# Biases and the last norm's weights: one row by DMA, spread over partitions by GpSimd

## What was changed

The GLU bias, the q/k bias, the two rows of gate biases and the last norm's weights are each loaded onto partition 0 alone, and a GpSimd partition broadcast copies the row to the partitions that need it. The q/k bias is issued at chunk 1 instead of chunk 10. The readers wait for the new semaphore bias_spread, and the two semaphores of the rope factors become one.

```diff
--- before.py
+++ after.py
@@ -417,6 +417,7 @@
         attn_par_loaded = sem("attn_par_loaded")
         bglu_loaded = sem("bglu_loaded")
         bqk_loaded = sem("bqk_loaded")
+        bias_spread = sem("bias_spread")
         bgate_loaded = sem("bgate_loaded")
         xres_loaded = sem("xres_loaded")
         gfin_loaded = sem("gfin_loaded")
@@ -439,7 +440,6 @@
         k_ms_ready = sem("k_ms_ready")
         k_rstd_ready = sem("k_rstd_ready")
         k_normed = sem("k_normed")
-        k_rope_gained = sem("k_rope_gained")
         k_roped = sem("k_roped")
         k_turned = sem("k_turned")
         kt_stored = sem("kt_stored")
@@ -567,8 +567,7 @@
                 if t >= 2:
                     sp.wait_ge(x_squared, t - 1)
                 if t == 1:
-                    sp.wait_ge(k_rope_gained, 4)
-                    sp.wait_ge(rope_gained, 4)
+                    sp.wait_ge(rope_gained, 8)
                 sp.dma_start(x_tok[t % 2][:, :], x_all[P * t:P * t + P, :]).then_inc(xtok_loaded[t], 16)
 
             for c, (kind, n, q) in enumerate(ORDER):
@@ -596,7 +595,7 @@
                 load(down_chunk(ROUNDS - 1) + n, w_down[n, ROUNDS - 1])
 
             sp.wait_ge(chunk_used, FIN_C + 1)
-            sp.dma_start(g_fin[0:OWN, :], g_final.partition_broadcast(OWN)).then_inc(gfin_loaded, 16)
+            sp.dma_start(g_fin[0:1, :], g_final.partition_broadcast(1)).then_inc(gfin_loaded, 16)
 
             for n, ready, count in ((0, y_left_ready, 1), (2, y_right_ready, 1), (1, y_left_ready, 2),
                                     (3, y_right_ready, 2)):
@@ -643,12 +642,18 @@
             pool.wait_ge(meansq_ready, 1)
             root(x_rstd[0:LOC, TT:TT + 1], x_ms[0:LOC, TT:TT + 1]).then_inc(rstd_ready, 1)
 
+            pool.wait_ge(bglu_loaded, 16)
+            both_halves = glu[:, :, :].rearrange("p two n -> p (two n)")
+            pool.partition_broadcast(both_halves[0:LOC, :], both_halves[0:1, :], channels=LOC).then_inc(bias_spread, 1)
+            pool.wait_ge(bqk_loaded, 16)
+            pool.partition_broadcast(b_qk[:, :], b_qk[0:1, :], channels=P).then_inc(bias_spread, 1)
+
             pool.wait_ge(attn_par_loaded, 16 * 4)
             k_gain = qkg[:, 1, :].rearrange("p (j two) -> p two j", two=2)
             for n, (angle, which) in enumerate(((0, 0), (1, 1), (1, 0), (0, 1))):
                 pool.tensor_tensor(rope_k[:, n, :, :], rope_cs[:, angle, :, :],
                                    k_gain[:, which, :].unsqueeze(1).to_broadcast([P, TT, HALF]),
-                                   ALU.mult).then_inc(k_rope_gained, 1)
+                                   ALU.mult).then_inc(rope_gained, 1)
             gain = qkg[0:MIX, 0, :].rearrange("p (j two) -> p two j", two=2)
             for n, (angle, which) in enumerate(((0, 0), (1, 1), (1, 0), (0, 1))):
                 pool.tensor_tensor(rope_q[0:MIX, n, :], rope_lc[0:MIX, angle, :], gain[:, which, :],
@@ -658,6 +663,9 @@
             root(x_rstd[:, 0:TT], x_ms[:, 0:TT]).then_inc(rstd_ready, 1)
             pool.wait_ge(k_ms_ready, 1)
             root(k_rstd[:, :], k_ms[:, :]).then_inc(k_rstd_ready, 1)
+            for w in range(2):
+                pool.wait_ge(bgate_loaded, 16 * 2)
+                pool.partition_broadcast(gates[w][0:MIX, :], gates[w][0:1, :], channels=MIX).then_inc(bias_spread, 1)
             pool.wait_ge(q_ms_ready, 1)
             root(q_rstd[0:MIX, :], q_ms[0:MIX, :]).then_inc(q_rstd_ready, 1)
 
@@ -678,6 +686,8 @@
 
 
             pool.wait_ge(gfin_loaded, 16)
+            pool.partition_broadcast(g_fin[0:OWN, :], g_fin[0:1, :], channels=OWN).then_inc(bias_spread, 1)
+            pool.wait_ge(bias_spread, 5)
             for n in range(2):
                 pool.wait_ge(y_added, n + 1)
                 pool.tensor_tensor(x_g[0:OWN, n, :], x_res[0:OWN, block_cols(n)], g_fin[0:OWN, block_cols(n)],
@@ -855,20 +865,19 @@
                     loc_squares()
                     load_params()
                 if i == 1:
-                    act.dma_start(glu[0:LOC, :, :].rearrange("p two n -> p (two n)"),
-                                  b_in[U_G * WIDE:GATE_G * WIDE].partition_broadcast(LOC)).then_inc(bglu_loaded, 16)
+                    act.dma_start(glu[0:1, :, :].rearrange("p two n -> p (two n)"),
+                                  b_in[U_G * WIDE:GATE_G * WIDE].partition_broadcast(1)).then_inc(bglu_loaded, 16)
+                    act.dma_start(b_qk[0:1, :], b_in[0:V_G * WIDE].partition_broadcast(1)).then_inc(bqk_loaded, 16)
                 if i in KV_AT:
                     kv_highs(KV_AT.index(i))
                 if i in X_SQUARE_AT:
                     x_square(X_SQUARE_AT.index(i))
-                if i == 10:
-                    act.dma_start(b_qk[:, :], b_in[0:V_G * WIDE].partition_broadcast(P)).then_inc(bqk_loaded, 16)
                 if i == GATE_LOAD_AT:
 
                     act.wait_ge(chunk_used, C_OF["v", 0, 0] + 1)
                     for w in range(2):
-                        act.dma_start(gates[w][0:MIX, :], b_in[GATE_G * WIDE + D * w:GATE_G * WIDE + D * w + D]
-                                      .partition_broadcast(MIX)).then_inc(bgate_loaded, 16)
+                        act.dma_start(gates[w][0:1, :], b_in[GATE_G * WIDE + D * w:GATE_G * WIDE + D * w + D]
+                                      .partition_broadcast(1)).then_inc(bgate_loaded, 16)
                 if i in K_SQUARE_AT:
                     k_squares(K_SQUARE_AT.index(i))
                 if i == K_NORM_AT:
@@ -1075,7 +1084,7 @@
                 part = block_cols(n // 2)
                 dve.wait_ge(chunk_used, end_of("glu", n))
                 if n == 0:
-                    dve.wait_ge(bglu_loaded, 16)
+                    dve.wait_ge(bias_spread, 1)
                     dve.wait_ge(rstd_ready, 1)
                 both = glu[0:LOC, n % 2, part]
                 dve.scalar_tensor_tensor(out=both, in0=bank[4 + n][0:LOC, :], scalar=x_rstd[0:LOC, TT:TT + 1],
@@ -1109,7 +1118,7 @@
             def gate_evacuate(n):
                 dve.wait_ge(chunk_used, end_of("gate", n))
                 if n == 0:
-                    dve.wait_ge(bgate_loaded, 16 * 2)
+                    dve.wait_ge(bias_spread, 4)
                 g = gates[n // DQ][0:MIX, block_cols(n % DQ)]
                 dve.scalar_tensor_tensor(out=g, in0=bank[gate_bank(n)][0:MIX, :],
                                          scalar=x_rstd[0:MIX, TT:TT + 1], in1=g,
@@ -1138,7 +1147,7 @@
                 if t == 0:
                     dve.wait_ge(chunk_used, K_END)
                     dve.wait_ge(rstd_ready, 2)
-                    dve.wait_ge(bqk_loaded, 16)
+                    dve.wait_ge(bias_spread, 2)
                 dve.scalar_tensor_tensor(out=k_tok[:, t, :], in0=bank[t][:, :], scalar=x_rstd[:, t:t + 1],
                                          in1=b_qk[:, block_cols(K_G)], op0=ALU.mult,
                                          op1=ALU.add).then_inc(k_evacuated, 1)
@@ -1154,7 +1163,7 @@
 
             def rotate_k(n):
                 ts = slice(2 * n, 2 * n + 2)
-                dve.wait_ge(k_rope_gained, 4)
+                dve.wait_ge(rope_gained, 4)
                 dve.wait_ge(k_normed, TT * KV_HEADS)
                 if n > 0:
                     dve.wait_ge(k_roped, n)
@@ -1169,7 +1178,7 @@
                                          op0=ALU.mult, op1=ALU.add).then_inc(q_evacuated, 1)
 
             def rotate_q():
-                dve.wait_ge(rope_gained, 4)
+                dve.wait_ge(rope_gained, 8)
                 dve.wait_ge(q_squared, HEADS)
                 pairs = q_tok[0:MIX, :].rearrange("p (h j two) -> p h j two", h=HEADS, two=2)
                 factors = [rope_q[0:MIX, f, :].unsqueeze(1).to_broadcast([MIX, HEADS, HALF]) for f in range(4)]
@@ -1377,7 +1386,7 @@
             step(dve.tensor_reduce(y_ss[0:OWN, :], y_part[0:OWN, :], AX.X, ALU.add))
             mean_square(y_ms[0:OWN, :], y_ss[0:OWN, :], D).then_inc(y_ms_ready, 1)
             dve.wait_ge(y_rstd_ready, 1)
-            dve.wait_ge(gfin_loaded, 16)
+            dve.wait_ge(bias_spread, 5)
             for n in (2, 3):
                 piece = x_res[0:OWN, block_cols(n)]
                 dve.scalar_tensor_tensor(out=piece, in0=piece, scalar=y_rstd[0:OWN, :],
```

## The computation

```python
def reference(x, norm_mix_g, w_in, b_in, ..., norm_final_g):
    h = rmsnorm(x, norm_mix_g[l])
    z = h @ w_in[l] + b_in[l]
    q, k, v, cv, gates = jnp.split(z, SPLITS, axis=-1)
    q = apply_rope(rmsnorm(q, q_norm_g[l]), cos, sin)
    k = apply_rope(rmsnorm(k, k_norm_g[l]), cos, sin)
    a = block_attention(q, k, v) @ w_attn_o[l]
    u, ug = jnp.split(cv, 2, axis=-1)
    c = depthwise_conv(u * jax.nn.sigmoid(ug), conv_dw_w[l], conv_dw_b[l])
    c = jax.nn.silu(layernorm(c, conv_ln_g[l], conv_ln_b[l])) @ w_conv_o[l]
    g_a, g_c = jnp.split(jax.nn.sigmoid(gates), 2, axis=-1)
    x = x + (g_a * a + g_c * c) @ w_out[l]
    h2 = rmsnorm(x, norm_ffn_g[l])
    gt, val = jnp.split(h2 @ w_ffn_up[l], 2, axis=-1)
    gt = depthwise_conv(gt, ffn_dw_w[l], ffn_dw_b[l])
    x = x + (jax.nn.silu(gt) * val) @ w_ffn_down[l]
    return rmsnorm(x, norm_final_g)
```

## Where the time went without the edit

| what | value |
|---|---|
| time, median of 3 runs | 828.15 us (826.65 to 828.86) |
| the profiled execution | span 824.5 us on its slowest core (815.3 to 824.5 us over the cores) |
| busy PE / DVE / ACT / POOL | 86% / 80% / 66% / 5% |
| DMA, mean over the span | 308 GB/s, 253.71 MB |
| chain that ended last | PE 37%, DMA 34%, DVE 16%, ACT 8% |
| issue to landing: glu bias / q,k bias / g_fin | 28.2 us / 12.2 us / 15.5 us |
| size of these / of the two gate rows' loads | 768, 768, 512 KB / 528 KB each |

### Profiler output for the unedited kernel

One profiled execution on the slowest core, in us unless ns is written; L12 is line 12 of the kernel. 1 busy time (PEld: TensorE's weight loads), 2 busy tenths in 40 slices (PEclk: granted clock), 3 DMA queues, 4 the chain that ended last, 5 costly groups with the idle time before them and its releaser, 6 DMA issues.

```text
span 824.5 us, 8123 instructions; the slowest of 8 cores (815.3 to 824.5 us)
## 1 busy us (share of the span) xinstructions
PE 712.1 (86%) x3102; PEld 474.9 (58%) x3102; DVE 655.7 (80%) x558; ACT 545.8 (66%) x543; POOL 40.1 (5%) x40
## 2 busy tenths in 40 slices
PE   3879978797899998999999998997978788786874
PEld 2657755574666665566565665655655555554551
DVE  3466688886958778878899989989887888788895
ACT  4367646635367788756788868867666666667665
POOL 2100000202000000000060000000000000000001
PEclk9899989997999999999999999999999999999996
DMA  8999997538689987999999999999999999999994
GB/s 262 280 342 335 344 344 242 166 128 291 203 284 313 342 305 272 326 346 341 347 322 343 346 344 335 335 343 347 345 321 344 349 346 324 344 343 348 327 299 90
DMA packets 38411, 253.71 MB, mean 308 GB/s; under 512 B 4540, under 2 KB 5374, under 8 KB 8446
## 3 DMA queue, kind: packets, MB, share of 16 engines
q1 hardware_dynamic: 37120, 249.32, 89.7%
q10 hardware_dynamic: 1252, 3.87, 1.8%
HBM read 252.64 MB, written 0.52 MB: 307 GB/s over the span
## 4 chain that ended last, share of the span: by engine, by line
PE 37%; DMA 34%; DVE 16%; ACT 8%; issue 3%; SPq 1%; POOL 1%; DVEq 0%; POOLq 0%; ACTq 0%
DMA w_raw<-w_down_dram 16%; PE bank L1397 10%; PE bank L1398 9%; PE bank L1399 9%; DVE w_low L1049 9%; DMA w_raw<-w_up_dram 8%; DMA w_raw<-w_in_dram 8%; ACT w_high L713 5%; DVE conv_prod L1131 2%; PE bank L1411 2%; DMA g_fin<-g_final_dram 2%; DVE conv L1135 2%; PE bank L1412 2%; PE bank L1569 1%; PE bank L1462 1%
## 5 line engine op out<-in xcount | busy, mean ns | idle before, releaser
L1049 DVE TENSOR_TENSOR w_low<-w_raw,w_high 128x2048 fp32r<-128x2048 f32 x223 | 507.1, 2290 | 141.9 <-ACT w_high L713 140.9
L713 ACT ACTIVATE w_high<-w_raw 128x2048 fp32r<-128x2048 f32 x223 | 425.9, 1914 | 228.2 <-PE bank L1399 84.2
L1397 PE MATMUL bank<-w_high,loc_high 128*66 128x512 f32 (+1 forms) x224 | 96.2, 429 | 32.1 <-DVE w_low L1049 17.8
L1411 PE MATMUL bank<-w_high,u_pair 128*128 128x512 f32 x176 | 77.3, 439 | 39.8 <-DVE w_low L1049 37.0
L1398 PE MATMUL bank<-w_low,loc_high 128*66 128x512 f32 (+1 forms) x224 | 92.7, 414 | 0.0
L1399 PE MATMUL bank<-w_high,loc_low 128*66 128x512 f32 (+1 forms) x224 | 92.1, 411 | 0.0
L1411 PE MATMUL bank<-w_high,h_pair 128*128 128x512 f32 x176 | 72.3, 411 | 18.3 <-DVE w_low L1049 18.2
L1412 PE MATMUL bank<-w_low,u_pair 128*128 128x512 f32 x176 | 73.0, 415 | 0.0
L1411 PEld LDWEIGHTS bank<-w_high,u_pair 128*128 128x128 f32 x176 | 34.2, 194 | 65.7 <-DVE w_low L1049 39.5
L1397 PE MATMUL bank<-w_high,h_high 128*66 128x512 f32 x176 | 71.3, 405 | 0.7 <-DVE w_low L1049 0.5
L1398 PE MATMUL bank<-w_low,h_high 128*66 128x512 f32 x176 | 70.7, 402 | 0.0
(11 more groups left out here) (182 smaller groups left out, 820.4 us busy)
## 6 DMA issues: line engine op xcount, KB each, us to landing
w_raw<-w_up_dram SPq DMA_DIRECT2D x88, 1024.0 KB, 32.7
w_raw<-w_in_dram SPq DMA_DIRECT2D x63, 1024.0 KB, 12.9
w_raw<-w_down_dram SPq DMA_DIRECT2D x40, 1024.0 KB, 33.4
w_raw<-w_out_dram SPq DMA_DIRECT2D x16, 1024.0 KB, 21.4
w_raw<-w_attn_o_dram SPq DMA_DIRECT2D x8, 1024.0 KB, 6.2
w_raw<-w_conv_o_dram SPq DMA_DIRECT2D x8, 1024.0 KB, 9.5
kv_x<-xt_all_dram SPq DMA_DIRECT2D x4, 1024.0 KB, 25.8
x_tok<-x_all_dram SPq DMA_DIRECT2D x4, 1024.0 KB, 24.2
```

Of the source, the lines that this page charges most:

```text
L713: act.activation(high, w_raw[s][:, :], ACT.Copy).then_inc(high_split, 1)
L1049: dve.tensor_tensor(low[:, :], raw[:, :], high, ALU.subtract).then_inc(low_split, 1)
L1397: pe.matmul(ps, high[:, k0 + kk, :], wh, start=start, stop=False)
L1411: pe.matmul(ps, both, w_high[:, c % N_HIGH, part], start=first and kk == 0, stop=False)
```

## Expected

The prediction took the DMA engines to bound the first 120 us and the last weight piece to decide the end. 1 to 3 us saved in front and about 0 at the end gave 828.15 - 2 = 826.0 us, range 820.5 to 830.5.

## On the chip

The edit cost 1.8% of the run time.

The changed kernel took 842.82 us (median of 4 runs, 840.13 to 845.56), the kernel before 828.40 us beside it (826.65 to 828.86). The ratio is 1.0178, with a 95% interval of 1.0161 to 1.0194: slower by 14.4 us, where 826.0 us had been forecast. Run again later, on a chip where all cores show a lower clock (0.86 to 0.90 instead of 0.96), it was 843.51 against 828.18 us, ratio 1.0187 (1.0163 to 1.0212).

A forecast was written before the change was run, and what follows sets the result against it.

The forecast's parts named there:

- Length of the broadcasts: GpSimd, front and end: up to 5 us for 2,048 columns and 4 for 1,536, about 3 us each if quicker.
- When the rope products end: GpSimd in the front: behind two broadcasts, with parameters landing some us earlier, the rope products end at 43 to 46 us.
- The dry DMA queue: Front: with less in it, the DMA queue runs dry for about 2 to 4 us.
- 1 to 3 us saved at the front: Front, net of removed bias bytes and the later rope products: 1 to 3 us saved.
- worst case: Broadcasts of 6 us and more hold back SyncE's front loads and the final norm: 831 us; slower had chance 0.23.
- The gates: At 142 to 162 us, DMA share 0.53: repeated gate biases cost nothing, so taking them away brings nothing.
- The saved bytes: DMA-bound front: 0.77 MB of GLU bias and 0.77 MB of q/k bias removed, 2.3 us each, 4.6 us saved.
- The end: Last norm: y_rstd 0 to 2 us late behind g_fin's broadcast, last pieces 1 to 2 us earlier; sum about 0.

## Afterwards

### Why the prediction was wrong

The main cause of the 14.4 us is that GpSimd's eight rope products (the rope factors times the norm gains, rope_k and rope_q) came late and SyncE's stream of weight loads waits for them. GpSimd's two new broadcasts stood ahead of these products. They took only 2.30 and 1.80 us, but going from a broadcast to an ordinary product left GpSimd idle for 7.1 to 10.2 us, and the rope_k products behind it took 4.3 to 8.4 us instead of 2.9 to 4.0. SyncE's second x_tok load went out at 57.5 us instead of 40.0 (medians over the cores), the DMA share fell to 0.30 at 42 to 62 us on the slowest core, and k_rstd (the inverse root of k's norm) came 8.1 us later. With the same five broadcasts, but the two early ones behind the rope products, the kernel took 834.78 us against 834.59 for the kernel before on that chip (ratio 1.0043, 0.9998 to 1.0087), where the change as made has 1.0178 and 1.0187. On that same chip, over the cores with a clock of 0.95 and above, the mean span was 819.9 us before the change, 820.6 with the rope products first, and 828.4 with the early broadcasts ahead of them and the gate rows loaded by repeating DMAs.

That the idle stretch belongs to the switch and not to the rows is shown by a broadcast of one element put into the kernel before: 9.73 us idle ahead of it and 9.84 us behind it, and the same hole in the DMA queue (share 0.32). That GpSimd loads other code in these stretches is the likeliest reading, but it is not shown: no row has the loading itself. Why the products behind the stretch are slow, and unevenly so, isn't shown either. The Trainium skill (GPSIMD Engine Reference, section 2.1, Instruction dispatch) states that the first call to a freshly loaded kernel costs about 6 us with no visible instruction in the profile. The traces here agree that nothing is shown, but the stretch was 7 us at the end of the kernel and 7 to 13 us in the front, in both directions, and the measurement decides.

Point by point:

- **Length of the broadcasts.** 3 to 5 us for a row of 2,048 floats and 3 to 4 for 1,536 were taken from the product x_g. In the front they took 2.30 to 3.50 and 1.80 us, the gate rows 2.6. Too long, and harmless there.
- **When the rope products end.** This is the step that failed. They were put at 43 to 46 us, by adding up the work alone; they ended at 55.5 to 60.0 us. The missing term, put at nothing without a reason, is the switch of GpSimd from a broadcast to a product: 7.1 to 10.2 us idle, plus 3.2 to 5.6 us by which the eight rope products behind it took longer than 4.0. The dry DMA queue was foreseen, with 2 to 4 us; a share of 0.30 over 20 us is about 14 us on the slowest core. "1 to 3 us saved at the front" became 8.1 us lost at k_rstd. The prediction's worst case, 831 us with SyncE's loads held back, had the right place, but a wrong reason (broadcasts of 6 us and more) and too small a size.
- **The gates.** The prediction read from a DMA share of 0.53 that the bytes of the gate rows are worth nothing, and stopped there. The two broadcasts of 2.6 us ran beside VectorE's k rotation and held two operations up, 2.65 and 2.64 us instead of 0.69: 3.9 us on the way from k_rstd to q_rstd (k's and q's inverse roots). It lasted 49.7 to 51.1 us before, 53.5 to 54.6 after, and 49.6 to 50.9 us with the gate rows loaded by repeating DMAs again. The Trainium skill (SBUF — State Buffer, section "Who interferes with whom") states that a VectorE instruction with two inputs in SBUF contends with a GpSimd instruction that reads SBUF, and that the shared pair of ports is an exclusive lock. By that rule a product that meets a broadcast lasts until the broadcast's end, and the trace agrees: each of the two began some 0.4 us behind the start of a broadcast of 2.6 us and ended some 0.4 us behind its end.
- **The saved bytes.** 1.5 MB less in the front was to bring 4.6 us, because the DMA share was 0.98 to 0.99 there. With the two early rows alone, broadcast behind the rope products, the kernel was 2.5 us slower than before (830.69 against 828.18 us, ratio 1.0036, 1.0022 to 1.0050). The windows before already had the reason to doubt it: at 62 to 82 us TensorE was busy for 20.00 of 20.00 us too. VectorE also waited 3.1 to 6.8 us for the GLU row then. Which of the two ate how much isn't settled. The 281 GB/s at 22 to 42 us, which the prediction thought might come from the repeated reading, were mostly a matter of the core: in the same execution, with the same repeated rows, four cores moved 325 to 349. Two readings speak for some worth of the bytes, but each is one execution, and not side by side. On two cores at a clock of 0.96 k_rstd came at 136.3 and 141.8 us, with all five broadcasts and the rope products first, against 142.8 and 144.2 on the same two cores before. And with the one-element broadcast and all repeated rows, k_rstd came at 151.4 us where the second x_tok load went out at 54.8, and at 157 where it went out at 58.5; in the changed kernel, without these rows, it came at 147.2 to 149.9 for 55.5 to 55.7, and at 151.4 to 152.5 for 57.5 to 58.0.
- **The end.** About 0 was forecast, with y_rstd, the last inverse root, 0 to 2 us late behind g_fin's broadcast. On seven cores it was 0.1 to 1.7 us late, on one 7.9, as x_g's product also stands behind a switch of 7 us, which the forecast lacked here too. Whether the sum of about 0 holds is open. From h_rstd (the FFN's inverse root) to y_rstd the changed kernel took 4.6 us more than the kernel before in the first pair of executions, in the median, half of it before g_fin was even loaded. On another chip it took 0.8 us less than the kernel that broadcasts the early rows alone.

### What to carry to other kernels

Before an operation of another kind is put into a queue that runs ordinary operations, price the switch into it and out of it, not only its busy time: here 4.1 us of broadcasts put the work behind them off by 16 us (end at 57.9 instead of 41.9 us on the slowest cores), on an engine that was 5% busy. Then ask who waits for the work behind it: an engine that hardly works can still gate the stream of loads, through one wait for a buffer. Group operations of one kind, and put them behind the work that a queue waits for; and look at both the DMA share and TensorE's busy time before a removed byte is priced. Compare a rate with that of the same core: here the cores of one execution differed more than the two kernels did.

### What the runs showed of the hardware that was not expected

- GpSimd idled 7.1 to 10.2 us between a partition broadcast and the next product in the front of the changed kernel, 6.8 to 7.5 us at its end, and 8.7 to 13.0 us between a product (or a memset) and the next broadcast in the other kernels, where it waited for nothing that the trace shows.
- A partition broadcast of one element took 0.28 to 1.69 us; a row of 2,048 floats took 2.30 us on 96 partitions at best, and on 64 partitions up to 5.74 us at the end of the changed kernel, beside VectorE's work.
- Products right behind a switch could be slower, and unevenly: four of 0.74 us each took 2.85 us in all on one core and 11.63 us on another core of the same run.
- In one execution of the kernel before, at 22 to 42 us, four cores moved 274 to 289 GB/s and four 325 to 349, at nearly the same DMA share (0.98 to 1.02). With the repeated rows gone it was 301 to 314 and 342 to 352 (0.96 to 1.01). So a busy share near 1 doesn't say that the engines move what they can; why the cores differ is not shown.
